# Gated memory by head and query tile, head norm chunk by chunk, residual adds on GpSimd

## The diff under test

The chunks gi and gf become one chunk `gif`, with the four f rows at partition 32. The transposes of v are placed between the v products. The memory runs in 20 units of head and query tile: rows of the decay are spread to one unit's columns with the mask added by a bf16 product, scores come for all keys up to the tile, the value product takes query tiles as its stationary operand and v with a column of ones, so that queries lie on partitions and the row sum is column 256; the result is scaled by a column and transposed back. The o product, sigmoid, gate and squares go chunk by chunk; two squares of a head are added on VectorE, and one product with ones per head gives the sums, already spread to all partitions. In the closings GpSimd adds six of the sixteen parts (the last eight in the last closing, none in the first), and VectorE's order of steps changes; the transposed sums and roots of the second half come later. The first closing (`final`) only has its steps reordered. Blank lines are left out below.

```diff
-    for name, count in (("xb", 8), ("gate", 8), ("qk", 16), ("gi", 1), ("gf", 1), ("v", 8),
+    for name, count in (("xb", 8), ("gate", 8), ("qk", 16), ("gif", 1), ("v", 8),
                         ("o", 8), ("out_lru", 8), ("out_mlstm", 8)):
...
+        BY_POOL = {name: [] if name == "final" else list(range(6)) if name in AFTER else list(range(8, 16))
+                   for name in CLOSES}
...
+        def close_pool(pool, name):
+            r = resid(True)
+            for i, m in enumerate(BY_POOL[name]):
+                f, c = m % 8, half(m // 8)
+                pool.wait_ge(term_ready, count_of(name, m, True))
+                nc.gpsimd.tensor_tensor(r[f][:, c], r[f][:, c], SCR[:, 2, half(i % 2)], ALU.add).then_inc(added_up, 1)
...
+                if m in BY_POOL[name]:
+                    i = BY_POOL[name].index(m)
+                    if i > 1:
+                        wait_updated(dve, name, BY_POOL[name][i - 2])
+                    stt(SCR[:, 2, half(i % 2)], y[:, f, c], g[f], ps, ALU.mult, ALU.mult).then_inc(term_ready, 1)
+                    return
...
             mean(0)
             add(8)
             root(0)
-            done(9)
-            add(9)
+            if name == "final":
+                done(9)
             update(0)
-            done(10)
-            add(10)
+            if name != "final":
+                done(9)
             update(1)
             low(0)
+            done(10)
+            update(2)
+            low(1)
             done(11)
+            add(9)
+            update(3)
+            low(2)
+            add(10)
+            update(4)
+            low(3)
             add(11)
-            for m in range(2, 16):
+            update(5)
+            low(4)
+            mean(1)
+            update(6)
+            low(5)
+            root(1)
+            for m in range(7, 16):
                 update(m)
                 low(m - 1)
-                if m == 3:
-                    mean(1)
-                if m == 4:
-                    root(1)
             dve.drain()
...
+        VW = A_DIM + 1
+        MVT = AR[:, 19 * T1:19 * T1 + 4 * A_HEADS * VW].rearrange("p (j h m) -> p j h m", h=A_HEADS, m=VW)
+        MVT_REST = AR[:, 8 * T1:8 * T1 + A_HEADS * VW].rearrange("p (h m) -> p h m", m=VW)
...
+        ML_UNITS = [(h, i) for h in range(A_HEADS) for i in (3, 4, 2, 0, 1)]
+        N_UNITS = len(ML_UNITS)
...
+        def mlstm_pe(pe):
+            product(pe, CHUNKS["gif"], 1, YH, YL, follow=True)
...
+                product(pe, CHUNKS["v"] + f, 1, YH, YL, follow=True)
+                if f == 1:
+                    pe.wait_ge(st["lru_sg"], DT)
+                if 0 < f < DT - 1:
+                    turned(f - 1)
             pe.wait_ge(st["ml_m"], 1)
-            pe.wait_ge(st["lru_sg"], DT)
+            pe.wait_ge(st["ml_em"], 1)
+            pe.wait_ge(st["ml_vc"], DT - 2)
...
+            def spread_rows(n):
+                h, i = ML_UNITS[n]
+                w = tail(i)
+                if n >= 2:
+                    pe.wait_ge(st["ml_d"], n - 1)
+                for c in ([0, w] if i else [w]):
+                    mm(G[:, 2 + n % 2, c:c + w], ident[0:A_HEADS, h:h + 1].broadcast_to([A_HEADS, P]),
+                       NMR[:, P * i:P * i + w], start=True, stop=(c == 0))
+                mm(G[:, 2 + n % 2, w:2 * w], ident_b[:, :], mask_gb[:, 0:w], start=False,
+                   stop=True).then_inc(st["ml_bc"], 1)
+            def scores(n):
+                h, i = ML_UNITS[n]
+                w = tail(i)
+                if n >= 2:
+                    pe.wait_ge(st["ml_p"], n - 1)
+                for j in range(i + 1):
+                    r = tail(j)
+                    for e in range(2):
+                        last = mm(G[0:r, n % 2, w * j:w * j + w], MK[:, 2 * h + e, P * j:P * j + r],
+                                  MQ[:, 2 * h + e, P * i:P * i + w], start=(e == 0), stop=(e == 1))
+                last.then_inc(st["ml_s"], 1)
+            def values(n):
+                h, i = ML_UNITS[n]
+                w = tail(i)
+                pe.wait_ge(st["ml_p"], n + 1)
+                if n >= 2:
+                    pe.wait_ge(st["ml_o"], n - 1)
+                for j in range(i + 1):
+                    last = mm(G[0:w, 4 + n % 2, 0:VW], PM[n % 2][0:tail(j), w * j:w * j + w], v_rows(h, j),
+                              start=(j == 0), stop=(j == i))
+                last.then_inc(st["ml_pv"], 1)
+            def back(n):
+                w = tail(ML_UNITS[n][1])
+                pe.wait_ge(st["ml_o"], n + 1)
+                if n >= 2:
+                    pe.wait_ge(st["ml_h"], n - 1)
+                for e in range(2):
+                    last = nc.tensor.transpose(G[:, 6 + n % 2, P * e:P * e + w], HO[n % 2][0:w, P * e:P * e + P],
+                                               ident[0:w, 0:w])
+                last.then_inc(st["ml_bk"], 1)
+            pe.wait_ge(psum_free, CHUNKS["v"] + 8 + 4)
+            spread_rows(0)
+            spread_rows(1)
+            scores(0)
             pe.wait_ge(st["ml_vc"], DT)
+            for n in range(N_UNITS):
+                if n + 2 < N_UNITS:
+                    spread_rows(n + 2)
+                if n + 1 < N_UNITS:
+                    scores(n + 1)
+                values(n)
+                if n:
+                    back(n - 1)
+            def squares_sum(h):
+                pe.wait_ge(hn_pair, h + 1)
+                if h >= 2:
+                    pe.wait_ge(hn_dev, h - 1)
+                bank = 2048 + 1024 * (h % 2)
+                for a, b in pieces(0, T1):
+                    last = mm(GF[:, bank + a:bank + b], ones[:, :], HSQ[2 * h % 4][:, a:b], start=True, stop=True)
+                last.then_inc(hn_sum, 1)
+            product(pe, CHUNKS["o"], 1, YH, YL, follow=True)
+            back(N_UNITS - 1)
+            for f in range(1, DT):
+                product(pe, CHUNKS["o"] + f, 1, YH, YL, follow=True)
+                if f in (4, 6, 7):
+                    squares_sum(f // 2 - 2 if f < 7 else 2)
+            pe.wait_ge(h_low, split_end("lru"))
+            product(pe, CHUNKS["out_lru"], 1, XH, XL, follow=True)
+            squares_sum(3)
+            for f in range(1, 4):
+                product(pe, CHUNKS["out_lru"] + f, 1, XH, XL, follow=True)
+            product(pe, CHUNKS["out_lru"] + 4, 4, XH, XL, follow=True)
...
+            def decays(n):
+                h, i = ML_UNITS[n]
+                w = tail(i)
+                act.wait_ge(st["ml_bc"], n + 1)
+                if n >= 2:
+                    act.wait_ge(st["ml_p"], n - 1)
+                for j in range(i):
+                    nc.scalar.activation(DM[n % 2][:, w * j:w * j + w], G[:, 2 + n % 2, 0:w], ACT.Exp,
+                                         bias=decay_col(h, j))
+                nc.scalar.activation(DM[n % 2][0:w, w * i:w * i + w], G[0:w, 2 + n % 2, w:2 * w], ACT.Exp,
+                                     bias=decay_col(h, i, w)).then_inc(st["ml_d"], 1)
+            def scaled(n):
+                w = tail(ML_UNITS[n][1])
+                act.wait_ge(st["ml_rc"], n + 1)
+                if n >= 2:
+                    act.wait_ge(st["ml_bk"], n - 1)
+                nc.scalar.activation(HO[n % 2][0:w, :], G[0:w, 4 + n % 2, 0:A_DIM], ACT.Copy,
+                                     scale=FLOOR[n % 2][0:w, :]).then_inc(st["ml_o"], 1)
+            act.wait_ge(st["ml_col"], 1)
+            decays(0)
+            decays(1)
+            for n in range(N_UNITS):
+                if n + 2 < N_UNITS:
+                    decays(n + 2)
+                scaled(n)
+            def gate_square(f):
+                act.wait_ge(st["ml_gate"], f + 1)
+                if f >= 4:
+                    act.wait_ge(hn_sum, (f - 4) // 2 + 1)
+                nc.scalar.activation(HSQ[f % 4], MQ[:, f, :], ACT.Square).then_inc(hn_sq, 1)
+            def head_root(h):
+                act.wait_ge(hn_sum, h + 1)
+                bank = 2048 + 1024 * (h % 2)
+                nc.scalar.activation(HROOT[h], GF[:, bank:bank + T1], ACT.Sqrt, bias=EPS_COL,
+                                     scale=1.0 / A_DIM).then_inc(hn_dev, 1)
+            for f in range(DT):
+                split_high(act, CHUNKS["o"] + 2, 0, f)
+                act.wait_ge(psum_free, CHUNKS["o"] + f + 1 + 4)
+                nc.scalar.activation(MK[:, f, :], MK[:, f, :], ACT.Sigmoid).then_inc(st["ml_og"], 1)
+                if f:
+                    gate_square(f - 1)
+                if f in (5, 7):
+                    head_root(f // 2 - 2)
+            gate_square(DT - 1)
+            head_root(2)
+            for f in range(DT):
+                split_high(act, CHUNKS["out_lru"] + 2, 0, f)
+                if f == 0:
+                    head_root(3)
+                act.wait_ge(h_ready, READY_AT["mh"] + f + 1)
+                nc.scalar.activation(YH[:, f, :], SCR[:, 2 + f % 2, :], ACT.Copy).then_inc(h_high, 1)
...
+            def value(f):
```

(173 more changed lines are left out.)

227 lines of the change are left out of this document (61 added, 166 removed).

## The computation

```python
# per head, with log_f = log_sigmoid(f), b = cumsum(log_f), written in one piece over all tokens:
#   d[t, s] = exp(b_t - b_s + log_i_s - m_t) for s <= t,   m_t the running maximum
s = jnp.einsum('bhtd,bhsd->bhts', q, k) * d          # k scaled by 256 ** -0.5
num = jnp.einsum('bhts,bhsv->bhtv', s, v)
den = jnp.sum(s, axis=-1)
h = num / jnp.maximum(jnp.abs(den), jnp.exp(-m_t))[..., None]
...
h_a = jax.nn.sigmoid(o) * h_a
h_a = h_a * lax.rsqrt(jnp.mean(h_a * h_a, axis=-1, keepdims=True) + EPS)   # per head
h_a = h_a * mlstm_norm
h_b = _rg_lru_branch(xb, gate, ...)
y = jnp.concatenate([h_a, h_b], axis=-1) @ w_out
...
# the closing of a later block: residual + rms_norm(branch) * gain
```

## The kernel as it stood

| | us |
|---|---|
| time, median of 3 (3915.37 to 3923.37) | 3918.37 |
| the profiled execution's time | 3917.34 |
| its span | 3915.5 |
| TensorE busy (95%) | 3713.5 |
| VectorE busy (46%) | 1818.4 |
| ScalarE busy (32%) | 1259.7 |
| GpSimd busy (34%) | 1337.0 |
| last full chunk of v ends | 300.2 |
| first matmul of the o product starts | 431.82 |

### Its profile

How to read it: one execution, slowest core, us unless ns; L and a number is a source line. 1 busy time by engine, 2 the same in 40 slices (tenths; PEclk the granted TensorE clock), 3 DMA queues, 4 the chain that set the end, 5 groups by cost and what they waited for, 6 DMA issues and landing times.

```text
span 3915.5 us, 55013 instructions
## 1 busy us (share of the span) xinstructions
PE 3713.5 (95%) x20819; PEld 3158.9 (81%) x20819; DVE 1818.4 (46%) x2349; ACT 1259.7 (32%) x2090; POOL 1337.0 (34%) x547
## 2 busy tenths in 40 slices
PE   8988899999998899999999999999999987899998
PEld 8985799999985688888887788888888866578886
DVE  3752234446354544442336642325232589654224
ACT  3632232223134322232223442224222433643222
POOL 3330134444320344534443134443444300033443
PEclk9998899999997899999999999999999999999999
DMA  4220122222210122222222022222222212022222
GB/s 146 77 71 16 44 71 81 92 92 87 82 60 1 59 97 92 98 80 95 93 97 92 28 70 92 97 93 89 93 96 92 90 66 73 4 92 81 93 96 81
DMA packets 86570, 307.96 MB, mean 79 GB/s; under 512 B 9584, under 2 KB 11888, under 8 KB 86256
## 3 DMA queue, kind: packets, MB, share of 16 engines
q1 hardware_dynamic: 85968, 304.28, 22.5%
q10 hardware_dynamic: 416, 1.05, 0.1%
HBM read 303.19 MB, written 2.10 MB: 78 GB/s over the span
## 4 chain that ended last, share of the span: by engine, by line
PE 82%; DVE 12%; DVEq 2%; ACT 2%; issue 1%; ACTq 0%; DMA 0%; SPq 0%
PE psum L372 65%; PE psum L583 5%; DVE y_space L2501 2%; PE psum L621 1%; DVE arena L2523 1%; PE psum L1343 1%; PE psum L1330 1%; PE psum L601 1%; PE psum L1584 1%; DVE arena L1215 1%; DVE w_lo L2506 1%; DVE psum L833 1%; PE psum L1897 1%; DVE arena L1246 1%; DVE resid L835 1%
## 5 line engine op out<-in xcount | busy, mean ns | idle before, releaser
L337 POOL TENSOR_TENSOR w_lo<-w_raw,w_hi 128x1024 fp32r<-128x1024 f32 (+2 forms) x484 | 1207.3, 2495 | 2292.1 <-ACT w_hi L328 2292.1
L328 ACT ACTIVATE w_hi<-w_raw 128x1024 fp32r<-128x1024 f32 (+2 forms) x508 | 534.5, 1052 | 1869.7 <-PE psum L372 1858.3
L372 PE MATMUL psum<-x_hi,w_hi 128*128 128x512 f32 (+1 forms) x2744 | 908.7, 360 | 34.4 <-DVE w_lo L2506 31.5
L372 PE MATMUL psum<-x_lo,w_hi 128*128 128x512 f32 (+1 forms) x2744 | 905.1, 358 | 0.0
L372 PE MATMUL psum<-x_hi,w_lo 128*128 128x512 f32 (+1 forms) x2744 | 900.9, 357 | 0.0
L372 PE MATMUL psum<-y_hi,w_hi 128*128 128x264 f32 (+1 forms) x2288 | 637.2, 329 | 27.1 <-DVE arena L404 10.5
L372 PE MATMUL psum<-y_lo,w_hi 128*128 128x264 f32 (+1 forms) x2288 | 638.0, 329 | 0.0
L372 PE MATMUL psum<-y_hi,w_lo 128*128 128x264 f32 (+1 forms) x2288 | 635.7, 328 | 0.0
L372 PEld LDWEIGHTS psum<-x_hi,w_hi 128*128 128x128 f32 x2744 | 488.6, 189 | 124.4 <-DVE w_lo L2506 37.7
L372 PEld LDWEIGHTS psum<-x_lo,w_hi 128*128 128x128 f32 x2744 | 486.4, 189 | 78.7 <-issue 1.4
L372 PEld LDWEIGHTS psum<-x_hi,w_lo 128*128 128x128 f32 x2744 | 487.0, 189 | 76.7
(11 more groups left out here) (466 smaller groups left out, 4379.6 us busy)
## 6 DMA issues: line engine op xcount, KB each, us to landing
w_raw<-in_weights SPq DMA_DIRECT2D x567, 512.0 KB, 3.2
resid<-in_xT SPq DMA_DIRECT2D x8, 264.0 KB, 7.6
out_dram<-resid SPq DMA_DIRECT2D x16, 128.0 KB, 1.7
arena<-in_lru_w SPq DMA_DIRECT2D x1, 1024.0 KB, 10.0
rope_sb<-in_rope SPq DMA_DIRECT2D x1, 528.0 KB, 11.5
mats<-in_mats SPq DMA_DIRECT2D x1, 512.0 KB, 10.5
rope_sb<-in_rope ACTq DMA_DIRECT2D x1, 512.0 KB, 4.0
y_space<-in_pool_inv ACTq DMA_DIRECT2D x1, 512.0 KB, 4.6
```

The source lines that it names most:

```text
L328: nc.scalar.activation(weight_parts(n, i, c)[0][:, 0:w], RAW[:, (n + c) % 4, 0:w], ACT.Copy).then_inc(high_ready, 1)
L337: nc.gpsimd.tensor_tensor(wl[:, 0:w], RAW[:, (n + c) % 4, 0:w], wh[:, 0:w], ALU.subtract).then_inc(low_ready, 1)
L372: last = mm(o[:, a, :], wt[:, k * P:k * P + P], x[:, k, a * (w // banks):(a + 1) * (w // banks)], start=(k == 0 and p == 0), stop=(k == kt ...
```

## Forecast, written ahead of the run

TensorE was taken to bound the kernel almost everywhere. Minus 31 (memory), 6 (gate chunk), 4 (head norm), 10 (closings) and 2 (very end) summed to minus 53 us, 3865 us, 8 times in 10 between 3832 and 3895.

## On the chip

The edit saved 2.2% of the run time.

The kernel took 3834.36 us (median of 4 runs, 3832.48 to 3837.85) against 3920.36 us for the kernel before on the same chip: a ratio of 0.9783, 95% interval 0.9766 to 0.98. The profiled executions have spans of 3915.5 and 3830.6 us, so 84.9 us are to be placed.

| stretch | before, us | after, us | difference |
|---|---|---|---|
| start to the last products of v | 299.9 | 290.5 | -9.4 |
| from there to the first product of o (gated memory) | 131.9 | 87.1 | -44.8 |
| o, gate, head norm, out_lru and out_mlstm, to the first low part behind them | 130.1 | 117.4 | -12.7 |
| from there to the last low part after the second layer's attention (its code is unchanged) | 779.2 | 775.7 | -3.5 |
| closings and the later blocks, to the end | 2574.4 | 2559.9 | -14.5 |

A forecast was written before the change was run, and what follows sets the result against it.

The forecast's parts named there:

- the memory: Gated memory, first transposes to o product: five query tiles per head, two ahead, about 100 instead of 131 us, minus 31.
- the v product: Products of v and gates: the merged gate chunk removes 48 products at 50 us per 411, minus 6 us.
- the head norm: Head norm behind the o product: one ones product per head and the steadier clock, together minus 4 us.
- One price: Gated memory: a product of 128 columns costs about 0.28 us, read from five transposes in 1.40 us.
- The two terms beside the products: Gated memory, beside 82 us of products: 10 us for start and handovers, and transposes of v within about 100.
- The closings: Closings: residual add leaves VectorE, first parts ordered earlier, minus 10 us, and minus 2 at the very end.
- The rival: Closings and memory: GpSimd holds up 30 low parts 1.8 us, twenty units stall 1.5 us; near 3940 us, slower 0.05.

## Afterwards

### Why the prediction was right, and where it was too small

The forecast was faster by 53 us, to 3865 us with a range from 3832 to 3895; the measured time is 3834.36 us, 86 us below the kernel before beside it. That is inside the range by 2.4 us only: the places and the signs were right, and three parts (the memory, the v product and the head norm) were too small.

**The main cause: look-ahead in the gated memory, -44.8 us (forecast -31).** The cut into 20 units lets TensorE make the rows of the unit after next and the scores of the next one while VectorE and ScalarE weight and scale the present one. TensorE has no wait within the four heads, where before it had 23 to 25 us of work in heads of 28 to 30 us. With the units run one after another, products and shapes unchanged, the memory took 172.4 us instead of 87.1 and the kernel 3921.27 us: the gain is the overlap. The new shape without it is 40.5 us dearer than the old memory, which also went tile by tile without look-ahead (20 waits for VectorE's weighting, 12.0 us). No run gave the old key tiles a look-ahead, so what the new shape adds under overlap is not shown.

The forecast added up the products of the four heads to 82 us, and they took 83.2. That match is partly luck. The 83.2 us ran at a mean granted clock of 0.88, while the one head at full clock took 18.3 us, from which four would take 73 us (an estimate). One price was misread: the ten records that took 1.40 us before are ten transposes of one record each, so that a transpose costs 0.14 us. The forecast read them as five products and took 0.28 us for a product of 128 columns; in the changed kernel one takes 0.24 us (eight records, two per product, from 355.11 to 356.05 us), so the price came out near by luck. The two terms beside the products were too dear. The 10 us for start and handovers shrank to 3.9 us ahead of the first head and nothing between the units. The forecast's total of about 100 us left 8 us for the transposes of v; six of their eight groups now stand between the v products, at about 0.46 us each, and two within the 3.9 us.

The overlap pays twice. With the units one after another 39.3 us are waits, and the granted clock of the stretch falls to a mean of 0.58. Idle products put into these pauses brought the clock to 0.90, the memory from 172.4 to 132.6 us and the kernel from 3921.27 to 3882.76 us, so about 40 of the 85 us come back with the clock. The Trainium skill, page TensorE: Matmul & The Clock Gate, Part 1, says that the throttled state is the default and that activity releases it; the trace agrees, with 0.58 against 0.90 for the same useful work. The sums of the head norm, below, show that TensorE without a pause is not always enough.

**The v product, -9.4 us (forecast -6).** The merged gate chunk gives 5.9 us, as forecast (an estimate: 48 products at 50 us per 411; no run has it alone). The forecast missed a wait that the trace of before had: 8.79 us in the v product, because VectorE left PSUM full while it worked through log1p on four rows. The new code takes v chunks within that chain. Against these 14.7 us stand the six groups of transposes of v, about 2.8 us, and 3.1 us of new waits ahead of two of them. These lines are from the timelines of TensorE, before and after; the first has the wait, the second shows that five transposes of v delay the next product by 0.46 us only, where in a block of their own two groups took 1.6 us:

```profile
263.21 0.81 PE L372 MATMUL psum<-y_hi,w_hi 128*128 128x264 f32 x2 [8.79 <-DVE arena L404]
```

```profile
271.37 0.71 PE L1249 MATMUL psum<-ident,arena 128*128 128x128 f32 x5
271.83 0.49 PE L375 MATMUL psum<-y_hi,w_hi 128*128 128x264 f32 x2
```

With the takes put back behind the chain the o product of the changed kernel started 10.7 us later and the kernel took 3841.68 us. The early takes alone, put into the kernel before, removed its wait but left the median at 3918.27 us (3917.93 us without them): in the profiled execution the later attention, whose code is the same, took 7.4 us longer. A gain at this place can be lost later.

**The head norm, -12.7 us (forecast -4).** The sums by one-column products stood in TensorE's way at full length: 80 records in 12.95 us, and 40 records for the spreading in 4.6 us. Made twice, the sums cost 14.3 us more (3932.25 us against 3917.93). After, the four ones products take 5.8 us with one wait of 4.4 us (second fence). They also give the sums on all partitions, so the spreading is gone. That is 17.6 us against 10.2. The forecast gave the one ones product per head and the steadier clock 4 us together and priced neither row.

TensorE does not pause within the one-column sums, and still the granted clock fell to half in them (first fence, the two parts of that row before); from there a record took about twice as long.

```profile
494.17:498.60 4.43, 4.43 (x41) 4.43 (x41) 1.00 0.00 0
498.60:507.12 8.52, 8.52 (x41) 8.43 (x40) 0.50 0.23 75
```

```profile
L1348 PE MATMUL psum<-arena,ones 128*128 128x512 f32 (+1 forms) x16 | 5.8, 486 | 4.4 <-DVE arena L1561 4.4
```

The rest of the 12.7 us fits the half clock: before, the granted clock was 0.50 over the first 5.4 us of the o product and over 5.1 us of the product behind the sums. No run isolates that.

**The closings, -14.5 us (forecast -12).** Right in kind and nearly in size. With all adds back on VectorE in the new order the kernel took 3847.99 us, and the closings with the later blocks were 8.1 us shorter than before instead of 14.5: the order of steps and the engine both bring something. Which brings more is not shown, since the closings of the changed kernel, untouched, took between 2553.5 and 2559.9 us in four profiled executions. GpSimd's add takes 0.742 us where VectorE's took 0.42, yet it runs beside VectorE. The last closing shows the new pace: VectorE's parts start every 0.68 us, each held back 0.2 us by GpSimd (timeline of VectorE after), against 1.08 us before.

```profile
3825.14 0.48 DVE L859 SCALAR_TENSOR_TENSOR arena<-arena,vecs_sb,psum 128x256 f32<-128x256 f32 x1 [0.20 <-POOL resid L724]
3825.82 0.48 DVE L859 SCALAR_TENSOR_TENSOR arena<-arena,vecs_sb,psum 128x256 f32<-128x256 f32 x1 [0.20 <-POOL resid L724]
```

**The rival came true in neither half.** By it GpSimd's adds would hold up 30 of VectorE's low parts by 1.8 us, and each of the 20 units would stall TensorE by 1.5 us; the forecast put that at 3940 us, though its own terms give about 3950. The low parts have nearly the same median (0.480 against 0.479 us) and longest case (2.28 against 2.31 us) as before; some more of them are long, but all 96 together take 2.7 us more (before and after, below), and TensorE waits less for them. The stall per unit is what the look-ahead removes: with the units one after another TensorE waited 36.5 us within them, 1.8 us per unit.

```profile
L842 DVE SCALAR_TENSOR_TENSOR x_lo<-resid,vecs_sb,x_hi 128x256 fp32r<-128x256 f32 x96 | 62.8, 654 | 3.4 <-ACT x_hi L754 1.7 <-issue 0.5
```

```profile
L872 DVE SCALAR_TENSOR_TENSOR x_lo<-resid,vecs_sb,x_hi 128x256 fp32r<-128x256 f32 x96 | 65.5, 682 | 9.8 <-ACT x_hi L780 8.6
```

**Not forecast: -3.5 us in code that was not changed.** Nearly all of it is the second layer's attention (318.9 us before, 315.7 after), which ran at a mean granted clock of 0.89 instead of 0.87. It is no merit of the change: three variants of the changed kernel, with this code untouched, took 779.2 to 780.0 us in this stretch, like the kernel before (779.2), and one took 775.6, like the changed kernel (775.7).

### What to carry to other kernels

A chain of small steps between engines costs its waits and, behind them, the matmul clock; give TensorE the next unit's products before the present unit's results return, and price the stretch by its products, with no term for handovers and with the clock that it will have. Cutting work smaller paid here only with that overlap: the cut alone cost 40.5 us more than the old code, and with overlap it saved 44.8. Read TensorE's longest single waits and its many-record groups in the stretch before forecasting; both the 8.8 us wait and the 12.95 us of one-column products stood in the trace of before.

### What the runs showed of the hardware

- Idle matmuls made a variant faster: in the changed kernel without look-ahead, 58 more products of 256 columns, placed in TensorE's pauses, took 38.5 us off (3921.27 to 3882.76 us), the mean granted clock of the stretch rising from 0.58 to 0.90.
- The attention, with the same code, took 315.7, 318.9 and 326.3 us in three profiled executions at mean granted clocks of 0.89, 0.87 and 0.86 (windows of the changed kernel, the kernel before, and the kernel before with early takes). A few us won ahead of such a stretch can appear larger or vanish.

```profile
918.20:1233.90 315.70, 290.04 (x1918) 244.82 (x1917) 146.26 (x251) 111.78 (x330) 63.35 (x25) 0.89 0.13 44
```

```profile
985.40:1304.30 318.90, 294.46 (x1916) 246.17 (x1916) 146.11 (x250) 111.85 (x330) 63.31 (x25) 0.87 0.13 44
```

```profile
977.50:1303.80 326.30, 300.96 (x1918) 251.25 (x1917) 145.99 (x250) 111.85 (x330) 63.30 (x25) 0.86 0.13 43
```

- An fp32 product with one moving column is no cheaper than a wide one of the main stream. At a granted clock of 1.00 it takes about 0.11 us per record (41 in 4.43 us), and it is two records (80 for 40 products); a product of 264 columns of the main stream is one record of 0.122 us (411 in 50 us). At a granted clock of 0.50 the one-column record takes about 0.21 us (41 in 8.52 us).
- A transpose is one record where an fp32 product is two: eight groups of five transposes show as 40 records.
- A busy TensorE can lose its clock: within 80 one-column records without a pause the granted clock fell from 1.00 to 0.50 after 4.4 us, and with 160 of them it stayed at 0.50 for the last 25.45 us.

```profile
493.60:519.05 25.45, 25.45 (x121) 25.45 (x121) 0.00 (x0) 5.53 (x7) 4.65 (x2) 0.50 0.13 42
```
